# Twenty constant matmuls ahead of the projections, and three small table loads on another queue

## What was changed

TensorE multiplies a block of ones by itself 20 times before its first real product, into a PSUM bank that is written again later. The loads of the two head gains and of the identity go from ScalarE's queue to SyncE's, behind the load of the first pair's x and ahead of the rotary table. The input gain stays on ScalarE's queue.

```diff
-    TURN_RING = 3
+    TURN_RING, WARM = 3, 20
...
             load_x(0)
+            for i, g in enumerate(("q_norm", "k_norm")):
+                sp.dma_start(g_qk[:, i, :], a[g].unsqueeze(0).broadcast_to([P, HD])).then_inc(const_in, 16)
+            sp.dma_start(ident[:], a["ident"]).then_inc(const_in, 16)
             load_rope(0)
...
             pe.wait_ge(m.consts_set, 2)
+            for n in range(WARM):
+                pe.matmul(ps[:, NORMS, 0:P], ones[:], ones[:, 0:P], start=True, stop=True)
             for k in range(KT):
                 own_keys_values(k)
...
             act.dma_start(g_in[:], a["norm_mix"]).then_inc(g_in_in, 16)
-            act.dma_start(ident[:], a["ident"]).then_inc(const_in, 16)
-            for i, g in enumerate(("q_norm", "k_norm")):
-                act.dma_start(g_qk[:, i, :], a[g].unsqueeze(0).broadcast_to([P, HD])).then_inc(const_in, 16)
             act.wait_ge(m.consts_set, 2)
```

## What the kernel has to compute

```python
h = rmsnorm(h_res, norm_mix)                       # h_res = [16 meta tokens, x], D_MODEL = 1024
proj = h @ w_in                                    # q (512), k (128), v (128), u (512)
q = apply_axial_rope(rmsnorm(q, q_norm), cos, sin) # 8 heads of 64
k = apply_axial_rope(rmsnorm(k, k_norm), cos, sin) # 2 heads of 64
attn = rmsnorm(gqa_bidirectional(q, k, v), attn_out_norm)
pool = rmsnorm(multiscale_pool(u, w_pool), pool_scale)
h_res = h_res + concat([attn, pool]) @ w_out
gu = rmsnorm(h_res, norm_ffn) @ w_ffn_in           # D_FF = 2816
h_res = h_res + (silu(gu[..., :D_FF]) * gu[..., D_FF:]) @ w_ffn_down
return rmsnorm(h_res, norm_final)[:, N_META:]
```

## Baseline

| | |
|---|---|
| time, median of 3 runs | 434.72 us (433.54 to 435.0) |
| profiled execution | 434.31 us, span of its slowest core (7) 432.2 us |
| TensorE busy | 408.4 us, 94% |
| VectorE, ScalarE, GpSimd busy | 297.6, 253.8, 174.7 us |
| first matmul | 9.41 us |
| TensorE idle before the norms' products (L706) at 40.63 us | 1.92 us, released by GpSimd's L583 |
| rotary table, first part: issued at 11.60 us | lands a median of 12.8 us later |
| the small tables on ScalarE's queue, from issue to landing | identity 7.1 us, head gains 7.9 and 14.4 us |

### Its profile

How to read it: one execution, slowest core, us unless ns; L and a number is a source line. 1 busy time by engine, 2 the same in 40 slices (tenths; PEclk the granted TensorE clock), 3 DMA queues, 4 the chain that set the end, 5 groups by cost and what they waited for, 6 DMA issues and landing times.

```text
span 432.2 us, 7387 instructions; the slowest of 8 cores (429.1 to 432.2 us)
## 1 busy us (share of the span) xinstructions
PE 408.4 (94%) x2854; PEld 368.3 (85%) x2854; DVE 297.6 (69%) x435; ACT 253.8 (59%) x426; POOL 174.7 (40%) x154
## 2 busy tenths in 40 slices
PE   1998999999999999989999999999999999999993
PEld 1477999887777767856999999999999999999992
DVE  4578799886868778669999755555655555555532
ACT  2576767746878887799657544444444444444450
POOL 0068876593869496576533221112111211121101
PEclk9999999999999999999999999999999999999995
DMA  7998989649100000002544766555555556551003
GB/s 185 285 312 264 323 293 274 216 93 318 55 2 0 0 2 0 2 1 63 183 151 140 229 206 190 176 182 189 196 180 179 181 194 191 179 173 44 2 1 97
DMA packets 21074, 64.27 MB, mean 149 GB/s; under 512 B 3088, under 2 KB 3984, under 8 KB 20144
## 3 DMA queue, kind: packets, MB, share of 16 engines
q1 hardware_dynamic: 20176, 63.41, 46.8%
q10 hardware_dynamic: 864, 0.40, 0.5%
HBM read 62.75 MB, written 1.05 MB: 148 GB/s over the span
## 4 chain that ended last, share of the span: by engine, by line
PE 76%; DVE 9%; POOL 5%; ACT 4%; issue 4%; DMA 2%; SPq 0%; DVEq 0%; ACTq 0%; POOLq 0%
PE ps L70 18%; PE ps L71 18%; PE ps L72 18%; PE ps L684 3%; PE ps L793 3%; PE ps L794 3%; PE ps L763 2%; PE ps L809 2%; PE ps L811 2%; PE ps L810 2%; DMA q_raw<-in_w_kv 2%; POOL x_lo L491 1%; DVE mx L1391 1%; DVE p_lo L352 1%; ACT rounded L65 1%
## 5 line engine op out<-in xcount | busy, mean ns | idle before, releaser
L647 POOL TENSOR_TENSOR silu<-silu,rs 128x256 f32<-128x256 f32 x22 | 31.0, 1409 | 149.4 <-ACT silu L1227 149.4
L352 POOL TENSOR_TENSOR p_lo<-probs,p_hi 128x512 fp32r<-128x512 f32 x32 | 43.4, 1363 | 30.7 <-ACT p_hi L65 30.2
L65 ACT ACTIVATE rounded<-ws_raw 128x1024 fp32r<-128x1024 f32 (+1 forms) x35 | 35.8, 1032 | 30.5 <-PE ps L72 27.7
L1058 ACT ACTIVATE probs<-ps 128x512 f32<-128x512 f32 (+1 forms) x68 | 40.9, 601 | 18.2 <-PE ps L794 17.3
L65 ACT ACTIVATE p_hi<-probs 128x512 fp32r<-128x512 f32 (+1 forms) x68 | 42.4, 630 | 0.0
L352 DVE TENSOR_TENSOR p_lo<-probs,p_hi 128x512 fp32r<-128x512 f32 x32 | 26.2, 820 | 16.5 <-ACT p_hi L65 16.4
L65 ACT ACTIVATE k_st<-ws_raw 128x1024 fp32r<-128x1024 f32 x19 | 20.1, 1060 | 24.2 <-PE ps L72 24.2
L1445 DVE TENSOR_TENSOR v_hi<-ws_raw,v_hi 128x1024 fp32r<-128x1024 f32 x18 | 25.0, 1387 | 12.1 <-ACT v_hi L65 12.1
L1445 DVE TENSOR_TENSOR k_st<-ws_raw,k_st 128x1024 fp32r<-128x1024 f32 x19 | 23.3, 1224 | 13.3 <-ACT k_st L65 13.3
L65 ACT ACTIVATE v_lo<-ws_raw 128x1024 fp32r<-128x1024 f32 x18 | 19.1, 1060 | 22.4 <-PE ps L72 22.4
L1445 DVE TENSOR_TENSOR rounded<-ws_raw,rounded 128x1024 fp32r<-128x1024 f32 x18 | 23.1, 1286 | 13.0 <-ACT rounded L65 13.0
(11 more groups left out here) (292 smaller groups left out, 1499.9 us busy)
## 6 DMA issues: line engine op xcount, KB each, us to landing
ws_raw<-in_w_stream SPq DMA_DIRECT2D x74, 512.0 KB, 3.8
ws_raw<-in_x_rest SPq DMA_DIRECT2D x7, 1024.0 KB, 9.5
x_tok<-in_x_tok SPq DMA_DIRECT2D x14, 512.0 KB, 8.6
qu_raw<-in_w_qu SPq DMA_DIRECT2D x12, 256.0 KB, 9.2
x_own<-in_x_own SPq DMA_DIRECT2D x4, 288.0 KB, 11.4
q_raw<-in_w_kv SPq DMA_DIRECT2D x2, 512.0 KB, 9.4
ws_raw<-in_w_qu SPq DMA_DIRECT2D x4, 256.0 KB, 13.6
ws_raw<-in_x_tok SPq DMA_DIRECT2D x2, 512.0 KB, 9.3
```

Source lines behind the costliest of these rows:

```text
L65: return act.activation(hi, src, ACT.Copy, scale=scale)
L352: subtract(dst[keys_of, n % RING, :], probs[keys_of, n % P_RING, :], p_hi[keys_of, n % RING, :].bitcast(F32), ALU.subtract).then_inc(pool_ ...
L1058: act.activation(probs[0:r, n % P_RING, :], ps[0:r, 4 + (g + kt) % 2, :], ACT.Exp, scale=SCALE).then_inc(exp_done, 1)
```

## A guess before measuring

TensorE, busy for 94% of the span, was taken as the bound, with the start's gain surviving only as far as the norms' products at 40.63 us allow. 434.7 less 1.1 gave 433.6 us, range 432.0 to 435.2.

## On the chip

New time over old: 1.0043, so close to no change.

The changed kernel takes 436.54 us (median of 20 runs, 435.48 to 437.5) against 434.71 us before (median of 20). The ratio is 1.0043, with a 95% interval of 1.003 to 1.0057: slower by 0.43%, 1.8 us.

The account below looks back on a forecast made before the run.

Parts of the forecast that it names:

- The cold stretch can be taken away in idle time.: TensorE's own keys and values: constant products run beforehand, while nothing else could, bring 48 instructions to the later pace.
- It costs 3.3 us.: Own keys and values on TensorE: 14.59 us for 48 instructions would become 11.3 us, 3.3 us less.
- The pace of 0.235 us: TensorE's later pace per instruction in the own keys and values, read as 17 instructions in 4.00 us.
- Without the small tables weights and own x come 0.5 to 1 us earlier, and the queries begin some 2 us sooner.: Early load queue: small tables moved behind x bring these loads 0.5 to 1 us earlier, TensorE's queries some 2 us.
- The own x that was read as the next limit: Second half of own keys and values needs x landing at 16.79 us, so they end near 22.4 us, not 24.0.
- Most of that is lost again at GpSimd and the rotary table; the low part of the second x tile can move up to about 26.6 us, and with it the norms' products.: GpSimd's table lands no sooner than 24.57 us; its x part moves from 27.36 us, gaining 0.75, perhaps 1.5 us.
- and with it the diagonal and the norms: Last wait of the start, norms' products at 40.63 us: moves with GpSimd's low part, 0.75 us gained, perhaps 1.5.
- Nothing gets later.: Start-up: not written in the prediction, whose central estimate counts only gains and takes 1.1 us off the time.
- The tables' place makes the rotary table 1.5 us late, GpSimd's chain and the norms follow, and the time is 435.9 us: the way to slower.: Load queue: three more issues and small packets ahead of the rotary table delay it 1.5 us; chance of slower 0.11.

## Afterwards

### Why the prediction was wrong

The forecast was 433.6 us with a range of 432.0 to 435.2; the kernel takes 436.54 us, slower where faster or no change was thought likely.

**Main cause.** The constant products and the earlier loads brought TensorE to the queries 2.4 us sooner (mean of the eight cores), but the weights of the fifth of the eight query steps, whose low part VectorE makes (the split), were ready 2.6 us later than before (31.0 us against 28.4). TensorE stood idle for 2.65 to 4.16 us ahead of that step and began it 1.0 us later than in the kernel before, and on seven cores its clock fell to 1.2 GHz in this pause or right behind it. The last four query steps then took 7.15 us on average instead of 5.59: 1.6 us lost to the clock. Less 0.8 us that came back behind the queries, the norms' products began 1.8 us later, and the time rose by 1.8 us.

The weights came late for two reasons. The rotary table, for which VectorE's key rotation ahead of them in its order waits, was ready for GpSimd 0.6 us later on average. And GpSimd began its low part of the second x tile 0.6 to 1.0 us ahead of VectorE's low part of the first: VectorE's part then took 2.46 to 2.89 us on the eight cores instead of 1.20, and its first split behind it 1.21 us instead of 0.67. With the constant products alone the same was seen on exactly the five cores that paused. No run changed GpSimd's order alone; this part is read from the timing.

With VectorE's splits of these weights put ahead of its other work, in the changed kernel, the time fell from 436.5 to 435.1 us; in the kernel before the same order gave nothing (434.44 against 434.54 us). With constant products in the pause, which keep the clock (1.00 on all eight cores) and don't bring the weights, it was 435.35 us, and the norms' products began 1.1 us sooner on average than in the changed kernel; there the interval of the time overlaps that of the changed kernel, and it is the traces that show it.

**Step by step:**

- *The cold stretch can be taken away in idle time.* Right in kind. On the core of the profile the 40 instructions of the constant products ended at 8.35 us, 0.62 us before the first real one, and the own keys and values took 12.84 us.
- *It costs 3.3 us.* Mis-sized: it was 1.75 us (14.59 less 12.84), and 2.0 us on the mean of the cores. The pace of 0.235 us came from dividing a window of 4 us by its 17 instructions, but one of them was a query product and one had begun before the window. The whole group gives 12.84 / 48 = 0.268 us.
- *Without the small tables weights and own x come 0.5 to 1 us earlier, and the queries begin some 2 us sooner.* Right together: the first product began 0.44 us sooner, the queries 2.2 us sooner; with the tables moved and no constant products the first product began 0.9 us sooner on average. The own x that was read as the next limit came well ahead: ScalarE split its last four tiles from 11.78 us, not from 16.79.
- *Most of that is lost again at GpSimd and the rotary table; the low part of the second x tile can move up to about 26.6 us, and with it the norms' products.* The first half held: it began at 26.10 us instead of 27.36, and the diagonal was ready at 38.0 us instead of 40.6. The failed step is "and with it the diagonal and the norms": the diagonal came earlier, the norms' products 0.4 us later on this core (41.06 us instead of 40.63) and 1.8 us later on average. The forecast took TensorE's early arrival and GpSimd's earlier start as harmless. It didn't ask what the fifth query step waits for: VectorE's split, which stands behind the key rotation, which waits for the table. The kernel before had no room there on this core: the weights were split at 29.5 us and TensorE took them at 29.62.
- *Nothing gets later.* This was silently assumed, and it failed for the split and for the pace. VectorE's low part of the first x tile took 2.48 us instead of 1.20, and the first split behind it 1.21 us instead of 0.67, with GpSimd's part begun 1 us before. So the fifth query step began at 30.76 us instead of 29.62, though the table had come 0.66 us earlier. And the clock fell.
- *The tables' place makes the rotary table 1.5 us late, GpSimd's chain and the norms follow, and the time is 435.9 us: the way to slower.* The table was late by that much only on single cores (in the changed kernel on core 0, 25.29 us instead of 23.80), and in the changed kernel it worked through VectorE's split and not through GpSimd's chain. With the tables alone moved, the table reached one core at 27.8 us, and that core was the slowest. In the profiled run of the change the work on the table began at 24.1 us on average against 23.5 before. The constant products alone measured 435.69 us (ratio 1.0021, 1.0005 to 1.0038), the tables alone 436.09 us (1.0016, 0.9995 to 1.0038). With both losses out (products, splits first, tables where they were) it was 434.07 us, against 435.12 us with the tables moved. How much of the 1.8 us is the queue's, apart from the pause, stays open, as the intervals of these last two ratios (0.9976 to 1.0004 and 0.9986 to 1.0021) overlap.

### What to carry to other kernels

Before an engine is sent ahead, follow what its next few steps wait for: it keeps only what the first of them that is not ready leaves. Ask as well whether another engine that now starts earlier slows the one that it waits for. Here the pause itself cost 1.0 us, as most of it was time won before, and the clock behind it 1.6 us. In this kernel reordering the producer's queue gave back 1.4 of the 1.8 us. Put tiny loads on a queue where nothing large stands behind them, and read every core, since the one with the latest load sets the time.

### What the runs showed of the hardware

- **Idle time and the clock.** Of 16 pauses of 2.25 to 4.16 us ahead of the fifth query step (changed kernel, products alone, tables alone) 13 were followed by a granted clock at the 1.2 GHz level, and nearly equal ones fell on both sides: 2.65 us on core 1 of the changed kernel kept the clock, 2.69 us on core 3 lost it. The fall can come after work has resumed, as on core 4 of the changed kernel, some 0.8 us behind a pause of 4.09 us. An idle time of 1.92 us ahead of the norms' products kept it in the kernel before, and ones of 1.40 and 1.90 us with the products alone lost some of it (0.89 from 34 to 50 us). The granted clock also reads 1.00 at the very start, where the first products are at the slow pace; there the pace shows what the column doesn't.
- **VectorE and GpSimd on the same kind of subtraction.** The low part of one x tile takes VectorE 1.20 us and GpSimd 2.4 us. With VectorE's order as it was, VectorE took 2.45 to 2.98 us where GpSimd had begun 0.47 to 1.0 us ahead; where VectorE began first or no more than 0.4 us behind, it kept 1.20 us and GpSimd took up to 5.67. VectorE's key rotation, which reads PSUM, kept its 0.42 us beside GpSimd. The Trainium skill ("GPSIMD Engine Reference", 1. Specifications) says that GpSimd shares its SBUF interfaces with VectorE and contends with instructions that have two SBUF inputs. The traces agree, and show which of the two waited here: VectorE where GpSimd had that much of a start, GpSimd otherwise, even with a start of 0.37 us.
- **Small loads in a large queue.** Three loads of 128 KB together left the main queue at 12 to 250 GB/s between 18 and 22 us on all but one core of the kernels with the tables moved, where 294 to 352 passed otherwise, and on core 7 of the changed kernel the engines read as idle for 2 us of it (7% busy). What they wait for is not shown.
